# One hybrid encoder layer on one core: head 0's expert query computed by itself, and two of five weight places turned into two more row places

**Profile.** How to read it: one execution, slowest core, us unless ns; L and a number is a source line. 1 busy time by engine, 2 the same in 40 slices (tenths; PEclk the granted TensorE clock), 3 DMA queues, 4 the chain that set the end, 5 groups by cost and what they waited for, 6 DMA issues and landing times.

```text
span 1732.9 us, 14732 instructions
## 1 busy us (share of the span) xinstructions
PE 1301.4 (75%) x3836; PEld 638.2 (37%) x3836; DVE 1276.2 (74%) x2688; ACT 679.2 (39%) x1923; POOL 1035.3 (60%) x1031
## 2 busy tenths in 40 slices
PE   7999788977777677978777678987778755555655
PEld 3445335633433334643333333653333311111111
DVE  1912789887757878978755878979665998988776
ACT  1322438652422336953422244964413232122112
POOL 0000467776655657776655657777566677777773
PEclk9999999989989899998999888998998987687678
DMA  9366999999999999999999999999999999999996
GB/s 328 121 222 212 344 409 409 409 409 409 409 409 409 405 389 409 409 407 409 410 409 409 409 369 409 408 392 409 409 409 409 409 402 409 409 409 409 409 409 275
DMA packets 188740, 663.62 MB, mean 383 GB/s; under 512 B 22385, under 2 KB 27889, under 8 KB 188401
## 3 DMA queue, kind: packets, MB, share of 16 engines
q0 software_dynamic: 147456, 536.94, 78.0%
q1 hardware_dynamic: 40624, 123.91, 19.1%
q10 hardware_dynamic: 576, 1.84, 0.3%
HBM read 660.50 MB, written 2.10 MB: 382 GB/s over the span
## 4 chain that ended last, share of the span: by engine, by line
DMA 39%; PE 22%; POOL 12%; DVE 11%; issue 8%; ACT 7%; SPq 0%; DVEq 0%; ACTq 0%; POOLq 0%
DMA ring<-in_peer_v,idx 30%; POOL ring L673 12%; PE acc L1611 7%; DMA ring<-in_peer_u,idx 7%; PE g L1423 4%; DVE ring L1277 4%; ACT arena L808 2%; DVE y L1294 2%; PE g L1414 2%; DMA wring<-in_w_in 2%; PE acc L1414 2%; PE tp L1352 1%; PE g L1407 1%; PE g L1403 1%; PE tp L1547 1%
## 5 line engine op out<-in xcount | busy, mean ns | idle before, releaser
L1611 PE MATMUL acc<-ring,diag 128*128 128x512 f32 x1024 | 614.2, 731 | 339.0 <-DMA ring<-in_peer_v,idx 314.8
L673 POOL DMA_INDIRECT ring<-in_peer_u,idx x512 | 509.6, 995 | 377.1 <-DVE idx L1243 195.0
L673 POOL DMA_INDIRECT ring<-in_peer_v,idx x512 | 525.2, 1026 | 298.8 <-PE acc L1611 146.3
L1277 DVE CUSTOM_DVE_ANT_0 ring<-ring,g 128x1024 f32<-128x1024 f32 x500 | 603.3, 1214 | 64.5 <-DMA ring<-in_peer_u,idx 61.6
L1611 PEld LDWEIGHTS acc<-ring,diag 128*128 128x128 f32 x1024 | 208.0, 222 | 653.9 <-issue 581.3
L1294 DVE SCALAR_TENSOR_TENSOR y<-ring,weight,y 128x1024 f32<-128x1024 f32 x196 | 251.5, 1283 | 170.9 <-DMA ring<-in_peer_v,idx 157.6
L907 ACT ACTIVATE gelu_a<-a_all 128x2 f32<-128x2 f32 x256 | 51.6, 201 | 649.5 <-DVE a_all L1277 648.6
L1423 PE MATMUL g<-wring,ta 128*128 128x512 f32 x608 | 288.0, 616 | 9.0 <-ACT ta L823 6.5
L1423 PEld LDWEIGHTS g<-wring,ta 128*128 128x128 f32 x608 | 121.1, 202 | 164.5 <-issue 149.7
L808 ACT ACTIVATE arena<-ident,conv_wT 128x128 f32<-128x128 f32 x372 | 116.7, 388 | 33.4 <-PE tp L1547 32.9
L910 ACT ACTIVATE weight<-gate,gelu_a 128x1 f32<-128x1 f32 x512 | 123.0, 287 | 8.4
(11 more groups left out here) (219 smaller groups left out, 1123.3 us busy)
## 6 DMA issues: line engine op xcount, KB each, us to landing
wring<-in_w_peer_query SPq DMA_DIRECT2D x56, 512.0 KB, 6.9
wring<-in_w_mix_out SPq DMA_DIRECT2D x32, 512.0 KB, 6.8
wring<-in_w_mem_q SPq DMA_DIRECT2D x32, 512.0 KB, 7.2
wring<-in_w_mem_out SPq DMA_DIRECT2D x32, 512.0 KB, 6.8
wring<-in_w_in SPq DMA_DIRECT2D x27, 512.0 KB, 7.5
wring<-in_w_mem_kv SPq DMA_DIRECT2D x16, 512.0 KB, 4.6
ring<-in_peer_u,idx POOLq DMA_INDIRECT x512, 12.9
ring<-in_peer_v,idx POOLq DMA_INDIRECT x512, 12.8
```

The costliest lines, as they stand in the source:

```text
L673: pool.indirect_dma_start(ring[:, number % RING, :], None, dram[table], bass.IndirectOffsetOnAxis(ap=idx[:, t % 2, s:s + 1], axis=0)) \
L1277: dve.tensor_tensor_reduce(out=ring[:, number % RING, :], in0=ring[:, number % RING, :], in1=row_of(t) if in_sbuf else g23, scale=1.0, sca ...
L1611: ins = pe.matmul(acc[:, b * 512:(b + 1) * 512], diag[:, n % DIAGS, :], ring[:, number % RING, b * 512:(b + 1) * 512], start=beat == 0, st ...
```

**Starting point.**

| what | value |
|---|---|
| measured time | 1733.69 us |
| profiled execution | 1734.66 us |
| its span | 1732.9 us |
| busy: PE, DVE, POOL, ACT | 1301.4, 1276.2, 1035.3, 679.2 us |
| moved by DMA | 663.62 MB, mean 383 GB/s |
| chain that ended last, largest shares | DMA 39%, PE 22%, POOL 12%, DVE 11% |
| time share of rows' queue / weights' queue on the 16 engines | 78.0% / 19.1% |

**Reference program.**

```python
D_MODEL, SEQ, PEER_HEADS, PEER_N_KEYS, PEER_TOPK = 1024, 512, 8, 128, 16      # float32 throughout
h = x + hybrid_mixer(rms_norm(x), w_in, ...)          # attention and a 31-tap convolution, w_mix_out
h = h + memory_cross_attention(rms_norm(h), mem, ...) # w_mem_q, w_mem_kv, w_mem_out, each 1024 wide
h = h + peer_channel_mixer(rms_norm(h), w_peer_query, peer_sub_keys, peer_u, peer_v)
return rms_norm(h, final_norm_g)

def peer_channel_mixer(hn, ...):
    q = (hn @ w_peer_query).reshape(B, S, 8, 2, 128)               # 256 columns for each head
    top_s, top_i = lax.top_k(einsum('bshpd,hpnd->bshpn', q, peer_sub_keys), 16)
    # 16 x 16 sums of both halves, the best 16 of them, expert = i0 * 128 + i1
    a = gelu(einsum('thkd,td->thk', peer_u[expert], hn))           # 128 rows of 4 KB for each token
    return einsum('thk,thkd->td', a * softmax(best_s), peer_v[expert])   # and 128 more
```

**Change tried.**

1. `RING` (row places) goes from 13 to 15, `WRING` (weight places) from 5 to 3. The loads of constants that SyncE issues between weights are renumbered; the place of the `EARLY` loads, ahead of chunk 5 of `mem_out`, is not.
2. For tile 0 the chunks of `peer_00` become `peer_a` (head 0) and `peer_b` (head 1): four paired chunks each, a pair being two row blocks of 256 columns, 256 KB as a chunk of `peer_00` was. Head 0's copy, turn, scores and save follow `peer_a`; head 1's follow `peer_b`. `peer_01` keeps its eight chunks and moves to bank 2 of `g`.
3. The chunks of `latent` are paired too, in all tiles: four of 416 KB in place of eight of 208 KB.

```diff
-RING = 13
-WRING = 5
+RING = 15
+WRING = 3
...
-           "peer_00": ("w_peer_query", 0, 512), "peer_01": ("w_peer_query", 512, 512),
+           "peer_a": ("w_peer_query", 0, 256), "peer_b": ("w_peer_query", 256, 256), "peer_01": ("w_peer_query", 512, 512),
...
+PAIRED = {"latent", "peer_a", "peer_b"}
+
+def chunks_of(which):
+    return KT // 2 if which in PAIRED else KT
...
-         + gemm("peer_00", 0, 4) + [("turn", "expert_gain"), ("peer_row",)] + gemm("peer_00", 4) + [("quarter_copy", 0)] + gemm("peer_01", 0, 1)
-         + [("turn", "peer_00"), ("keep", "peer_00")] + gemm("peer_01", 1, 2) + [("quarter_scores", 0), ("quarter_save", 0)]
-         + gemm("peer_01", 2) + [("quarter_copy", 1), ("turn", "peer_01"), ("keep", "peer_01"), ("quarter_scores", 1),
-                               ("quarter_save", 1)]
+         + gemm("peer_a", 0, 3) + [("turn", "expert_gain"), ("peer_row",)] + gemm("peer_a", 3) + [("early_copy", 0)]
+         + gemm("peer_b", 0, 2) + [("turn", "peer_a"), ("keep", "peer_a")] + gemm("peer_b", 2, 3)
+         + [("early_scores", 0), ("early_save", 0)] + gemm("peer_b", 3) + [("early_copy", 1)] + gemm("peer_01", 0, 2)
+         + [("turn", "peer_b"), ("keep", "peer_b")] + gemm("peer_01", 2, 3) + [("early_scores", 1), ("early_save", 1)]
+         + gemm("peer_01", 3) + [("early_copy", 2), ("turn", "peer_01"), ("keep", "peer_01"), ("early_scores", 2),
+                                 ("early_save", 2)]
          + gemm("peer_1") + choice(0, 1) + choice(1, 1) + [("expert_input",), ("peer_copy", 1), ("turn", "peer_1"), ("keep", "peer_1"),
                                             ("sub_scores", 1)])
...
-                  *chunks("latent", 3, 3, 4, 4, 5, 5, 6, 6),
+                  *chunks("latent", 3, 4, 5, 6),
...
-                sp.dma_start(wring[:, place(n), 0:cols], dram[name][k * P:(k + 1) * P, col:col + cols]) \
-                  .then_inc(w_landed[place(n)], 16)
+                if which in PAIRED:
+                    sp.dma_start(wring[:, place(n), 0:2 * cols].rearrange("p (a c) -> p a c", a=2),
+                                 dram[name][2 * k * P:2 * (k + 1) * P, col:col + cols]
+                                 .rearrange("(a p) c -> p a c", p=P)).then_inc(w_landed[place(n)], 16)
+                else:
+                    sp.dma_start(wring[:, place(n), 0:cols], dram[name][k * P:(k + 1) * P, col:col + cols]) \
+                      .then_inc(w_landed[place(n)], 16)
...
+            def early_copy(t, part):
                 act.wait_ge(*expert_row(t))
-                act.wait_ge(*used_all(t, f"peer_0{n}"))
+                act.wait_ge(*used_all(t, ("peer_a", "peer_b", "peer_01")[part]))
+                at = (0, 256, 512)[part]
+                cols = (256, 256, 512)[part]
+                act.activation(row_b[:, at:at + cols], g[:, part, 0:cols], ACT.Copy, scale=rinv[:, 3:4]) \
+                   .then_inc(pq_saved if part == 2 else pq_early, 1)
...
+            def early_save(t, part):
+                act.wait_ge(sub_ready, part + 1)
+                at, many = ((0, 2), (2, 2), (4, 4))[part]
+                act.activation(scores[:, at:at + many, :], early_bank(part).rearrange("p (s n) -> p s n", n=KEYS),
+                               ACT.Copy).then_inc(sub_saved, 1)
...
-                    dve.wait_ge(sub_saved, of_tile(t, 4, first // 2 + 1))
+                    dve.wait_ge(sub_saved, first + 1 if (t, first) in ((0, 0), (0, 1))
+                                else scores_number(t, first // 2 + 1))
...
+            def early_scores(t, part):
+                if part == 0:
                     pe.wait_ge(loaded["experts"], 48)
-                is_drained(t, f"peer_0{n}")
-                four_scores(t, 0, n)
+                is_drained(t, ("peer_a", "peer_b", "peer_01")[part])
+                at, many = ((0, 2), (2, 2), (4, 4))[part]
+                for b in range(many):
+                    last = pe.matmul(early_bank(part)[:, b * P:(b + 1) * P], qp_t[:, at + b, :],
+                                     sub_keysT[:, at + b, :], start=True, stop=True)
+                last.then_inc(sub_ready, 1)
```

More of the change, by code:

```diff
@@ L42 @@
            "mem_out": ("w_mem_out", 0, 1024), "peer_0": ("w_peer_query", 0, 1024),
-           "peer_00": ("w_peer_query", 0, 512), "peer_01": ("w_peer_query", 512, 512),
+           "peer_a": ("w_peer_query", 0, 256), "peer_b": ("w_peer_query", 256, 256), "peer_01": ("w_peer_query", 512, 512),
            "peer_1": ("w_peer_query", 1024, 1024)}
 TURNS = {"latents": 1, "conv": 1, "q": 2, "k": 2, "attention": 1, "mem_input": 2, "mem_query": 2,
-         "mem_probs": 2, "mem_output": 2, "peer_input": 2, "peer_0": 2, "peer_1": 2, "peer_00": 1, "peer_01": 1, "memory_keys": 4, "expert_gain": 2,
+         "mem_probs": 2, "mem_output": 2, "peer_input": 2, "peer_0": 2, "peer_1": 2, "peer_a": 1, "peer_b": 1, "peer_01": 1, "memory_keys": 4, "expert_gain": 2,
          "final_gain": 2, "x": 2}
@@ L60, in pairs, with gemm @@
     return [divmod(i, TAPS) for i in range(batch * TAP_BATCH, (batch + 1) * TAP_BATCH)]
-def gemm(which, first=0, end=KT):
-    return [("times", which, k) for k in range(first, end)]
+PAIRED = {"latent", "peer_a", "peer_b"}
+def chunks_of(which):
+    return KT // 2 if which in PAIRED else KT
+def gemm(which, first=0, end=None):
+    return [("times", which, k) for k in range(first, chunks_of(which) if end is None else end)]
 def choice(first, many=2):
@@ L255 @@
 BANK_NUMBER, BANK_AT, BANK_AFTER = bank_order()
-SECOND_BANK = {"latent": "x", "mem_query": "mem_input", "mem_out": "mem_output", "peer_0": "peer_input", "peer_00": "peer_input"}
+SECOND_BANK = {"latent": "x", "mem_query": "mem_input", "mem_out": "mem_output", "peer_0": "peer_input", "peer_a": "peer_input"}
 GAINS = [(t, args[0]) for t, name, *args in PROGRAM if name == "gain"]
@@ L467, in build @@
         pq_saved = sem("peer_query_saved")
-        pq_quarter = sem("peer_query_quarter_saved")
+        pq_early = sem("peer_query_of_first_heads_saved")
         sub_ready = sem("sub_scores_ready")
@@ L526, in chunk_landed, with scores_number, early_bank @@
             return w_landed[place(n)], 16 * (n // WRING + 1)
+        def scores_number(t, banks):
+            return of_tile(t, 4, banks) + (1 if t or banks > 1 else 0)
+        def early_bank(part):
+            return g[:, 3, :] if part == 2 else g[:, part, 256:512]
         def gain_number(t, what):
@@ L531, in used_all @@
         def used_all(t, which):
-            return w_used, CHUNK_NUMBER[t, which, KT - 1] + 1
+            return w_used, CHUNK_NUMBER[t, which, chunks_of(which) - 1] + 1
         def bank_filled(t, what, n=0):
@@ L612, in _ @@
             sp.dma_start(tb[:, :, :], dram["xT"]).then_inc(x_landed, 16)
-            inputs_at = {chunks_before(t, ("mem_add",) if t else ("quarter_copy", 1)) + WRING: t + 1
+            inputs_at = {chunks_before(t, ("mem_add",) if t else ("early_copy", 2)) + WRING: t + 1
                          for t in range(TILES - 1)}
             for n in range(len(CHUNKS)):
-                if n == 2:
+                if n == 1:
                     inputs(0)
@@ L622, in _ @@
                         (latent_g[:, Q_RANK:], dram["kv_latent_g"].to_broadcast([P, KV_RANK]))])
+                if n == KT:
+                    constants("memory_t", [(memkv_gT[:, :], dram["memkv_gT"]), (memn_t, dram["memT"])])
                 if n == KT + 4:
-                    constants("memory_t", [(memkv_gT[:, :], dram["memkv_gT"]), (memn_t, dram["memT"])])
-                if n == 2 * KT:
                     constants("mask", [(mask[:, :], dram["mask"][LAST * P:, :])])
@@ L630, in _ @@
                         (conv_wT[:, :, :], dram["conv_wT"]), (conv_p[:, :, :], dram["conv_p"])])
-                if n == 2 * KT + 4:
+                if n == 2 * KT:
                     constants("memory", [
@@ L634, in _ @@
                         (mem_row, dram["mem"].rearrange("(m p) d -> p m d", p=P))])
-                if n == 5 * KT:
+                if n == 5 * KT - 4:
                     constants("experts", [
@@ L796, in keep @@
                     dst = {"mem_query": tb, "mem_probs": tb, "mem_output": ta, "peer_0": qp_t, "peer_1": qp_t,
-                           "peer_00": qp_t, "peer_01": qp_t[:, 4:8, :]}[what]
+                           "peer_a": qp_t, "peer_b": qp_t[:, 2:4, :], "peer_01": qp_t[:, 4:8, :]}[what]
+                    many = 2 if what in ("peer_a", "peer_b") else 4
                     for n in range(TURNS[what]):
-                        drain(t, what, n, dst[:, 4 * n:4 * n + 4, :])
+                        drain(t, what, n, dst[:, 4 * n:4 * n + many, :], blocks=many)
             def tap_diagonals(t, b):
@@ L873, in peer_copy @@
                 act.activation(row_b[:, :], g01, ACT.Copy, scale=rinv[:, 3:4]).then_inc(pq_saved, 1)
-            def quarter_copy(t, n):
+            def early_copy(t, part):
                 act.wait_ge(*expert_row(t))
-                act.wait_ge(*used_all(t, f"peer_0{n}"))
```

(57 more changed lines are left out.)

**Effect.** The edit cost 2.3% of the run time.

| | before | changed |
|---|---|---|
| median | 1733.62 us | 1773.88 us (1771.49 to 1774.04, 4 runs) |
| ratio | 1 | 1.0229, 95% interval 1.0216 to 1.0242 |
| span of the profiled execution | 1732.9 us | 1769.7 us |
| first expert row issued | 188.43 us | 208.49 us |
| moved by DMA, mean | 663.62 MB, 383 GB/s | 663.62 MB, 375 GB/s |

What follows compares the result with a forecast made beforehand. Bounds: tile 0's serial chain up to the first expert row at 188.43 us, then transfers at 397 to 409 GB/s. Later row start 5.5 + deferred bytes 5 + idle transfers 2 - row places 3 = +9.5 us: 1743 us, 1733 to 1753.

Steps and rivals of the forecast that it cites:

- the waits for weights in tile 0: Tile 0, ahead of the first expert row: three weight places cost 8.5 us in the projection, mixer's output, memory query and memory output.
- the idle transfers behind the first row: Behind the rows' start: refills among rows take 8.61 us, PE reaches its first row past what 15 places hold, 2 us.
- The refill against two chunks of work: Tile 0 gemms: a 4.64 us refill against 3.4 us of PE work; 1.5 us each for two gemms, 2.5 us first projection.
- The early weights: Memory output: 2.5 MB fall between its chunks 4 and 5, 6 us of transfer inside 13.75 us, about 3 us exposed.
- Head 0's own query: Tile 0, ahead of head 0's choice: half the work, about 1.7 us of PE saved, fewer chunks awaited; 3 us gained.
- Bytes deferred: Behind the start of the rows: about 2 MB more of query weights remain to be moved, 5 us.
- Two more row places: Behind the first expert row: places beyond 13 have only dips to fill, 9 us at most, of which 3 us expected.
- the dips: The two weakest full stretches behind the first row, 397 to 403 GB/s against 409 elsewhere; about 3 us and 6 us to fill.

**Why the prediction was wrong.**

The direction was right and the size was not: 1743 us (1733 to 1753) was forecast, +9.5 us, and 1773.88 us measured, +40 us. The steps that failed are the waits for weights in tile 0 (5.5 us for three stages and 3 us for the memory output) and the idle transfers behind the first row (2 us): they measured 12.1, 10.5 and 12.9 us.

**The main cause is the weight ring cut from five places to three.** With the places of before and the rest of the change the kernel took 1729.71 us, 3.5 us faster than before; with the places alone, 1783.97 us, 50.7 us slower. With 13 row places and the whole rest of the change in both, five weight places took 1729.71 us and three took 1776.21 us: the weight ring alone is 46.5 us. The cost is steep and not proportional: with four weight places and fourteen row places it took 1741.55 us. In the profiled executions 20.1 us of the 36.8 are a later first expert row and 16.7 us come behind it.

**The refill against two chunks of work: right mechanism, terms too small.** A refill is the transfer that fills a used weight place again. The prediction set one of 4.64 us against 3.4 us of PE work and took 1.5 us for each of two gemms and 2.5 us for the first projection. By its own figures 1.2 us exposed twice would be 2.4 us, not 1.5. Measured were 3.0 us (mixer's output), 3.6 us (memory query) and 5.5 us up to the memory keys' gemm, 12.1 us in place of 5.5. The forecast took two exposed refills in eight chunks; the timeline shows three waits of PE in the mixer's output (0.84, 0.47 and 0.26 us), and besides them PE is busy for 15.1 us in place of 13.9 in that gemm, at a granted clock of 1.00 both times. In the memory query there are three waits too, the longest 1.84 us. The 5.5 us are a low reading: with the paired latents and five weight places the memory keys' gemm started at 30.81 us, 2.4 us earlier than before, with three places at 38.72 us and, in variants of the changed kernel, up to 41.07 us. With four places the mixer's output went back to 13.98 us without a wait; three chunks are 5.2 us of work. The fastest landing of a refill in the changed kernel from 98 to 160 us, 3.3 us, agrees with the Trainium skill, DMA: Bandwidth & Descriptors, section "Anatomy of one DMA", which fits a transfer issued by GpSimd as a fixed part of about 2.0 us plus the bytes at 436 GB/s, an estimate of 3.2 us for 512 KB; these were issued by SyncE, and their median was 4.3 us.

**The early weights: named, and the worst mis-sized step.** The prediction saw that 2.5 MB would fall inside the memory output and priced it at 3 us, waits of that gemm included. The gemm grew by 10.5 us, from 13.75 to 24.2. SyncE issued them 4 us after the gemm's start, the chunk asked for behind them took 10.60 us to land, PE waited 7.02 us in one piece, and what it did next began at half its clock. With those loads moved two chunks up, back into the quiet time, the gemm took 16.8 us and the kernel 1766.12 us, 7.8 us faster; what is left, 2.9 us over the time before, is of the size of the refill waits in the two gemms ahead of it. The memory output is the largest single loss in tile 0.

**Head 0's own query: the net was nearly right, its parts were not.** 3 us were credited: 1.7 us of saved PE work and fewer chunks to be waited for, less the waits of a shorter ring. The distance from the memory output's end to the choice was 15.0 us before and 12.4 us in the changed kernel. With five weight places, where no wait for weights stands in it, it was 10.6 us, 4.4 us less; with three places and the old query it was 18.0 us. So the saving in work was more than twice the 1.7 us, and waits for weights took back 1.8 us of it; that the net came close to 3 us is in part luck. In three variants of the changed kernel with three weight places it was 13.5 to 13.8 us.

**Bytes deferred: right.** 2 MB and 5 us were forecast. 188.43 us at 223 GB/s are 42.0 MB ahead of the first row, 208.49 us at 191 GB/s are 39.8 MB: 2.2 MB, or 5.4 us at 409.5 GB/s, moved behind it.

**Transfers idle behind the first row: forecast 2 us, measured 12.9.** Lost transfer time (what the transfers fell short of 409.5 GB/s, in us) from the first row to 320 us went from 1.1 to 14.0 us. The prediction knew that refills take 8.61 us among the rows, but did not follow them through the other engines: the last query gemm, `peer_1`, took 28 us against 16, ACT and DVE stand behind it in program order (idle for 15.47 and 12.49 us until PE was done), and PE used its first row 40.2 us after its issue in place of 21.2. Fifteen places hold 19 us of rows by an estimate (15 x 512 KB at 409.5 GB/s), and GpSimd stopped for 14.45 us. With two chunks of that gemm held ready (13 row places, 3 weight places) the stop fell from 13.99 to 6.67 us and the time from 1776.21 to 1772.07 us. Of the loss in the changed kernel 2.9 us lie before 220 us, 5.8 us between 240 and 260 us, around that stop, and 5.5 us between 260 and 290 us; what makes the first and the last was not taken apart.

**Two more row places: forecast 3 us gained, none found where they were looked for.** From 320 to 1400 us, where the dips lie, the rate is 406 GB/s with 13 and with 15 places, and the lost transfer time 10.2 us before and 10.3 us after (added up from windows of 20 us). The changed kernel with 13 row places took 1776.21 us, 2.3 us above 1773.88, with overlapping intervals; an estimate of what two places hold during the one long stop (two rows of 512 KB at 409.5 GB/s, 2.6 us) would account for it, but a gain is not shown.

The terms by their measured size, in the profiled executions: 5.5 + 3.0 + 3.6 + 10.5 - 2.6 = +20.0 us to the first row, and 5.4 + 12.9 - 1.0 behind 1400 us = +17.3 us after it, against 36.8 us of span. The half us between the two is within the rounding of the GB/s.

**What to carry to other kernels.**

A ring of n places hides a refill only behind n - 1 chunks of work: compare the landing times in the serial stage (median 4.3 us, longest 5.2 us here from 98 to 160 us) with (n - 1) x the chunk's time (3.4 us with three places, 5.2 with four). The cost here was no slope: 11.8 us for the first weight place given up, 32.3 us for the second. When a ring is made shorter, every load that stands in the same queue by a chunk's number also moves later by the places given up; look where the large ones now land (2.5 MB went out 6 us ahead of a gemm before and 4 us inside it after). Places added to the side whose transfers already ran at 409 GB/s brought nothing that the runs could show, while time lost in the serial stage in front of it came back whole: 7.6 us off the memory output were 7.8 us off the kernel.

**What the runs showed of the hardware.**

A long wait of PE cost more than its length. After the 7.02 us wait in the memory output of the changed kernel the granted clock was 0.50, which is 1.2 of 2.4 GHz, and with four places the same after 5.67 us (changed kernel first, then the one with four places; columns as in the stretches above):

```profile
174.00:178.00 4.00, 0.00 (x0) 0.00 (x0) 0.00 (x0) 0.00 (x0) 0.00 (x0) 0.71 1.09 382
178.00:182.00 4.00, 2.49 (x3) 1.18 (x4) 0.00 (x0) 0.00 (x0) 0.00 (x0) 0.50 0.55 219
```

```profile
163.70:168.00 4.30, 4.28 (x5) 1.83 (x6) 0.00 (x0) 0.00 (x0) 0.00 (x0) 0.50 0.45 170
168.00:172.00 4.00, 3.83 (x8) 1.38 (x6) 0.13 (x1) 0.00 (x0) 0.00 (x0) 0.85 0.39 118
```

The Trainium skill, TensorE: Matmul & The Clock Gate, Part 1, gives 1.2 GHz as the clock of an idle array and 2.4 GHz as that of a busy one; the rows agree, with 0.50 behind the two long waits.

The next three chunks then took 6.87 and 8.12 us. At the start of the same gemm, with no wait ahead of them, three chunks took 5.32 us (in the kernel with the early weights moved up), so 1.5 and 2.8 us came on top of the waits:

```profile
165.98 5.32 PE L1458 MATMUL g<-wring,ta 128*128 128x512 f32 x12
```
